# One more TensorE product per attention step, into a spare PSUM bank

## The diff under test

A function `keep_warm` is added to TensorE's part of the attention and called once in each of the 33 iterations, between the scores and the transposes. It makes one product of a 128x128 weight tile and 512 columns, both of `hh`, into PSUM bank 7. Nothing reads the result and it signals no semaphore. Both attentions use the function, so there are 66 of these products.

```diff
+                def keep_warm():
+
+                    t.matmul(PS[:, 7, :], hh[:, 0, 0:P], hh[:, 0:2, :].rearrange("p k s -> p (k s)"),
+                             start=True, stop=True)
+
                 def values(i):
...
                     if i + 2 < n:
                         scores(i + 2)
+                    keep_warm()
                     if i < n:
                         turn_probs(i)
                     if i >= 1:
```

## The computation

```python
def _neighborhood_attention(h, w_qkv, rpb, w_o):      # "na", head dim 64
    ...
    s = jnp.einsum('bqhd,bkqjhd->bhqkj', q_r, k_g).astype(jnp.float32) + bias
    p = jax.nn.softmax(s.reshape(B, NA_HEADS, GRID_W, kh * kw), axis=-1)
    return jnp.einsum('bhqkj,bkqjhd->bqhd', p, v_g)
    ...
def _mla(h, w_down, q_norm, w_uq, kv_norm, w_ukv, w_o):   # "mla"
    ...
    s = (jnp.einsum('bqhd,bkhd->bhqk', qn, k_nope)        # 64 features
         + jnp.einsum('bqhr,bkr->bhqk', qr, k_rope)) * scale   # 32 features
    p = jax.nn.softmax(s, axis=-1)
    return jnp.einsum('bhqk,bkhd->bqhd', p, v)
```

## The kernel as it stood

| | |
|---|---|
| time, median of 3 runs | 1817.58 us (1816.38 to 1818.53) |
| the profiled execution's own time | 1818.67 us |
| its span in the trace | 1816.8 us |
| TensorE (PE) busy | 1551.3 us, 85% |
| VectorE (DVE) busy | 1260.1 us, 69% |
| ScalarE (ACT) busy | 848.6 us, 47% |
| mean granted TensorE clock | 0.882 of full speed |
| data moved by DMA | 403.12 MB, 222 GB/s on average |

### One profiled run, no edit

How to read it: one execution, slowest core, us unless ns; L and a number is a source line. 1 busy time by engine, 2 the same in 40 slices (tenths; PEclk the granted TensorE clock), 3 DMA queues, 4 the chain that set the end, 5 groups by cost and what they waited for, 6 DMA issues and landing times.

```text
span 1816.8 us, 21972 instructions
## 1 busy us (share of the span) xinstructions
PE 1551.3 (85%) x7718; PEld 1258.9 (69%) x7718; DVE 1260.1 (69%) x1629; ACT 848.6 (47%) x1175; POOL 42.3 (2%) x53
## 2 busy tenths in 40 slices
PE   3799879999698996999856999489999999999993
PEld 1787659777596675999745667367777776777772
DVE  7767549664686337787845223478988988988885
ACT  0534444344333223343233111167767777776773
POOL 0000000000000000000000000000000000000001
PEclk9989898999897577999977557589999999999997
DMA  9755328351495005677731002177897897797792
GB/s 400 279 187 207 119 79 309 133 207 70 171 348 199 0 24 208 256 280 291 284 114 43 5 0 93 51 274 290 344 391 313 335 400 313 317 420 312 317 407 82
DMA packets 60521, 403.12 MB, mean 222 GB/s; under 512 B 6422, under 2 KB 9622, under 8 KB 13980
## 3 DMA queue, kind: packets, MB, share of 16 engines
q1 hardware_dynamic: 52416, 379.48, 53.5%
q10 hardware_dynamic: 6012, 15.30, 2.3%
q0 software_dynamic: 2016, 7.34, 1.1%
HBM read 393.18 MB, written 8.91 MB: 221 GB/s over the span
## 4 chain that ended last, share of the span: by engine, by line
PE 55%; DVE 24%; ACT 7%; DMA 6%; issue 6%; POOL 1%; SPq 1%; DVEq 0%; ACTq 0%; POOLq 0%
DVE w_lo L1761 13%; PE PS L743 12%; PE PS L745 12%; PE PS L744 12%; DMA raw<-in_ws 6%; PE PS L842 5%; ACT w_hi L1314 3%; PE PS L863 3%; PE PS L852 2%; ACT xg L1441 2%; DVE acc L1778 1%; PE PS L973 1%; PE PS L953 1%; PE PS L830 1%; PE PS L813 1%
## 5 line engine op out<-in xcount | busy, mean ns | idle before, releaser
L1761 DVE TENSOR_TENSOR w_lo<-raw,w_hi 128x2048 fp32r<-128x2048 f32 x287 | 657.8, 2292 | 152.7 <-ACT w_hi L1314 127.3
L1314 ACT ACTIVATE w_hi<-raw 128x2048 fp32r<-128x2048 f32 x287 | 548.6, 1920 | 290.7 <-PE PS L745 240.3
L743 PE MATMUL PS<-w_hi,h_hi 128*128 128x512 f32 (+2 forms) x812 | 335.6, 413 | 33.7 <-DVE w_lo L1761 14.0
L744 PE MATMUL PS<-w_lo,h_hi 128*128 128x512 f32 (+2 forms) x812 | 318.9, 393 | 0.0
L745 PE MATMUL PS<-w_hi,h_lo 128*128 128x512 f32 (+2 forms) x812 | 318.7, 393 | 0.0
L743 PE MATMUL PS<-h_hi,w_hi 128*128 128x256 f32 x776 | 230.7, 297 | 27.2 <-DVE h_lo L1806 17.7
L744 PE MATMUL PS<-h_lo,w_hi 128*128 128x256 f32 x776 | 225.5, 291 | 0.0
L745 PE MATMUL PS<-h_hi,w_lo 128*128 128x256 f32 x776 | 225.1, 290 | 0.0
L743 PEld LDWEIGHTS PS<-w_hi,h_hi 128*128 128x128 f32 x812 | 156.4, 193 | 81.7 <-DVE w_lo L1761 27.7
L1778 DVE SCALAR_TENSOR_TENSOR acc<-raw,cs,acc 128x512 f32<-128x512 f32 x252 | 189.5, 752 | 8.9
L745 PEld LDWEIGHTS PS<-w_hi,h_lo 128*128 128x128 f32 x812 | 156.1, 192 | 32.7
(11 more groups left out here) (296 smaller groups left out, 1652.9 us busy)
## 6 DMA issues: line engine op xcount, KB each, us to landing
raw<-in_ws SPq DMA_DIRECT2D x359, 1024.0 KB, 6.2
y_rows<-ysb ACTq DMA_DIRECT2D x10, 512.0 KB, 8.4
rp<-in_rp ACTq DMA_DIRECT2D x1, 3072.0 KB, 11.6
ckb<-in_ck ACTq DMA_DIRECT2D x2, 1024.0 KB, 4.7
y_rows<-ones ACTq DMA_DIRECT2D x3, 512.0 KB, 9.5
x<-in_x SPq DMA_DIRECT2D x1, 1024.0 KB, 11.3
gpost<-in_gpost ACTq DMA_DIRECT2D x2, 512.0 KB, 5.1
x_rows<-xn_f ACTq DMA_DIRECT2D x2, 512.0 KB, 2.8
```

What stands on the lines that cost most here:

```text
L743: t.matmul(out, lhs[0], rhs[0], start=start, stop=False, skip_group_check=True)
L744: t.matmul(out, lhs[0], rhs[1], start=False, stop=False, skip_group_check=True)
L1314: a.activation(wh[:, SPL_AT[e.phase][i], :], raw[:, r, :], ACT.Copy).then_inc(*e.inc("hi"))
L1761: v.tensor_tensor(wl[:, s, :], raw[:, r, :], wh[:, s, :].bitcast(F32), ALU.subtract).then_inc(*e.inc("raw_used"))
```

## A guess before measuring

TensorE at 1.2 GHz was taken to bound both attentions. Raising its clock would save 84 us, less about 10 us for slow starts and fixed issue time, leaving 74 us and 1743 us, within 1730 to 1847 us.

## On the chip

Slower: a run takes 1.9% more time than it did.

The kernel with the added products takes 1852.72 us (median of 4 runs, 1849.24 to 1854.08) against 1818.05 us before (4 runs, 1816.38 to 1819.38). The ratio is 1.0191, with a 95% interval of 1.0178 to 1.0203: it is slower, by 34.7 us. The profiled execution took 1854.08 us, its span is 1852.3 us.

What follows compares the result with a forecast made beforehand.

Steps and rivals of the forecast that it cites:

- What bounds the two attentions: Both attentions: TensorE is the bound, busy for all 30 us shown at 1.2 GHz; VectorE, ScalarE and DMA have room.
- a denser, full-height product in each unit may release: Each attention unit: one added 128-row product may raise TensorE's clock from 1.2 to 2.4 GHz; chance of faster 0.70.
- recorded busy time does not decide: Both attentions: TensorE is recorded busy yet its clock stays low, so the clock does not follow recorded busy time.
- the clock rises and stays: Both attentions: a unit's work halves and the 0.23 us product comes on top; forecast 1743 us.
- one product in a unit is too little to release the clock: Both attentions, strongest way to the other side: added products only cost time, giving 1847 us; chance of slower 0.28.
- 66 x 0.46 us: Both attentions with the clock still low: 66 added products at 0.46 us each add 30 us.
- 1.49 and 2.06 us: Unit times at the raised clock, neighbourhood and latent attention: 1.26 + 0.23 and 1.83 + 0.23 us.
- the 84 us of the prediction: Saving over 32 units of each attention if the clock rises: 32 x 1.02 + 32 x 1.60 us.
- may gain a little: Transposes behind the attentions: might also speed up a little; no size given.

## Review

### Why the prediction was wrong

**What bounds the two attentions.** The prediction said that TensorE bounds them, at half its clock, with VectorE, ScalarE and DMA having room. That was right. When the clock was up, a unit (one head and half of the rows) of the neighbourhood attention took 1.39 us in place of 2.51 us, with TensorE still covered for 39.81 of 40 us.

**The clock, the step that failed.** The prediction's likeliest case was that "a denser, full-height product in each unit may release" the clock; it drew this from sixteen full-height transposes behind the attention, after which the clock rose. The clock stayed at 0.50 in both attentions until their last iterations, and this is the main cause of the loss: 66 products were added to the engine that sets the time, nearly all at 1.2 GHz, for 0.53 to 0.54 us each, 35 us in all against 34.7 us measured. The sixteen transposes stood by themselves, back to back; a unit puts its product among scores of 64 or 32 rows. Two products per unit left the clock at 0.50 too (1875.06 us); four per unit raised it to 1.00 (1806.67 us); four of only 32 rows did not (1918.65 us, clock 0.50). So it was right that rows count and that recorded busy time does not decide, and the step that failed is that one product in a unit would be enough. With the score products themselves widened to 128 rows and nothing added, the clock was 1.00 in both attentions (1723.91 us), so the score products are what keeps it down in the kernel as it is; how much of that is their rows and how much the gaps that come with them, this run leaves open.

The Trainium skill, page "TensorE: Matmul & The Clock Gate", section "Part 1: The HAM clock gate (the "warmup" mystery)", says that the gate goes by how busy TensorE has recently been. Taken as busy time in the trace, this case disagrees: in a window of each attention of the changed kernel the records cover 30.00 of 30.00 us and the granted clock is 0.50.

**Raising and holding.** The prediction had one case for "the clock rises and stays". They are two conditions. With twenty products ahead of the units and none in them the neighbourhood attention stayed at 1.00 to its end (1783.12 us, 37.1 us faster than the kernel before, 1820.22 us beside it), while the latent attention fell back within about four units, with one product per unit too. Its units have a 32-row score more; that this is the reason is not shown. In the changed kernel the neighbourhood attention begins at 0.50 and nothing raises the clock, and the latent attention begins at 1.00 and loses it in its first scores, at about 1008 us. Where the clock would hold, the product is not needed.

**The price of a product, a mis-sized term.** The prediction named the way in which it could be wrong, with a chance of 0.28: "one product in a unit is too little to release the clock", and a time of 1847 us, from 66 x 0.46 us. The mechanism is what happened, but a product cost 0.53 to 0.54 us, and that is why 1852.72 us lies above the range, which ended at 1847 us. With two products per unit the second added 0.43 us, so about 0.11 us of the first is not its columns. The load of its weights fits: behind the 64-row product it starts at 603.83 us in the changed kernel, with the product itself and not ahead of it:

```profile
603.83 0.29 PEld L858 LDWEIGHTS PS<-h_hi 128*128 128x128 f32 x1 [0.65 <-issue]
```

The Trainium skill, same page, section "Wait — 56ns, not 53.3ns?", gives 426.7 ns from start to start for back-to-back products of 512 columns at 1.2 GHz. The trace agrees for the second product, at 0.43 us.

**The saving if the clock had risen.** The prediction halved the whole unit and got 1.49 and 2.06 us with the product. With the clock up and one product, units took 1.66 and 2.29 us, since the steps of a unit did not quite halve (a score's step 0.63 us in place of 1.15 us); the 84 us of the prediction would have been 32 x 0.85 + 32 x 1.37 = 71 us. The transposes behind the attentions, which "may gain a little", did: the sixteen behind the neighbourhood attention took 1.97 us in place of 3.67 us, but the clock then fell to 0.50 for some 3 us of the products that follow.

### What to carry to other kernels

Where TensorE is covered by records and yet reads 0.50, look at the rows of its products, and test first what raises the clock and then what holds it; they are not the same. A row of full products in a wait that is there anyway can raise it cheaply: the twenty ahead of the neighbourhood attention put off its first transposes by 2.3 us and saved 32 x (2.51 - 1.39) = 36 us. Filler (products whose results nobody reads) inside the loop costs 0.27 us each with the clock up (units of 1.66 us against 1.39 us without it) and twice that, 0.54 us, when it is not, and one to a unit never made the difference here. When a forecast hangs on such a switch, the price of the failed case needs as much care as that of the good one: here it was the one that came.

### What the runs showed of the hardware

The granted clock behaves with a memory: the same units of the neighbourhood attention, with nothing added, run at 0.50 to the end when they start at 0.50 (1818.05 us), and at 1.00 to the end when twenty products have raised the clock ahead of them (1783.12 us).

Products of fewer than 128 rows leave more than rows unused: a 256-column fp32 score of 64 rows took 1.15 us to the next product at 0.50, one of 128 rows 0.85 us, because its loads of weights overlap. On the other hand, two products of 32 rows each can run beside each other when their rows differ. In the run with four products of 32 rows, which lie in rows 0 to 31, the timeline of the latent attention shows a score in other rows and an added product together, with starts 0.01 us apart (the last two lines). In every fourth unit the score lies in rows 0 to 31 too, and there the first added product starts 0.66 us behind it (the first two):

```profile
1084.16 1.22 PE L842 MATMUL PS<-kr,mr 32*128 32x256 f32 x2
1084.82 2.26 PE L858 MATMUL PS<-h_hi 32*128 32x512 f32 x4
...
1108.45 0.79 PE L842 MATMUL PS<-kr,mr 32*128 32x256 f32 x1
1108.46 0.79 PE L858 MATMUL PS<-h_hi 32*128 32x512 f32 x1
```

Units with the score in other rows took 4.52 us, every fourth one 5.37 us. Beside the 64-row scores of the neighbourhood attention no added product started this way, although half of these scores lie in rows 64 to 127.
